# Delta rule scan: keys times state first, the difference on VectorE, then the inverse

### Which function is being tuned?

```python
a_mat = jnp.where(strict, jnp.einsum('bhnid,bhnjd->bhnij', k_beta, k) * decay, 0.0)
t_inv = lax.linalg.triangular_solve(eye + a_mat, eye, ...)
u = jnp.einsum('bhnij,bhnjd->bhnid', t_inv, v * beta[..., None])
w = jnp.einsum('bhnij,bhnjd->bhnid', t_inv, k_beta * jnp.exp(gc)[..., None])
...
def step(state, inp):
    v_new = u_c - jnp.einsum('bhid,bhde->bhie', w_c, state)
    o_c = jnp.einsum('bhid,bhde->bhie', q_c, state) + jnp.einsum('bhij,bhje->bhie', a_c, v_new)
    state = state * jnp.exp(gl_c)[..., None, None] + jnp.einsum('bhid,bhie->bhde', kt_c, v_new)
```

### Which lines change?

`kdec` and `wTneg` are gone, with the 4 operations on VectorE, the 32 matmul instructions (16 products) on TensorE and the 4 copies on ScalarE that made them. A scan step now takes keys times state (`key_states`), then four operations on VectorE that add -exp(gc) times this to the values (`v_left`), then the inverse times the result (`v_news`). Pieces of the sparse attention stand at other points between the steps. The place of `kdec` is fresh for ("zn", 0), the place of `wTneg` for ("xq", 0); each later fresh load up to ("xk", 2) moves to another place, and ("xk", 3) isn't fresh any more.

```diff
-FRESH = {("gb", 3): 6, ("mix", 3): 7, ("xq", 0): 8, ("xq", 1): 9, ("xq", 2): 10, ("xq", 3): 11, ("xk", 0): 12, ("xk", 1): 13,
-         ("xk", 2): 14, ("xk", 3): 15, ("ff", 8): 16, ("ff", 9): 17}
+FRESH = {("zn", 0): 6, ("gb", 3): 7, ("mix", 3): 8, ("xq", 0): 9, ("xq", 1): 10, ("xq", 2): 11, ("xq", 3): 12, ("xk", 0): 13,
+         ("xk", 1): 14, ("xk", 2): 15, ("ff", 8): 16, ("ff", 9): 17}
...
-        SLOT_AT = [RT + 8 * n for n in range(NRING)] + [BT + 8, BT + 16, BT, GT + 32, GT + 16, GT + 24, XT + 8, XT + 16,
+        SLOT_AT = [RT + 8 * n for n in range(NRING)] + [GT + 32, BT + 8, BT + 16, XT + 16, BT, GT + 16, GT + 24, XT + 8,
                                                         AT + 8, AT + 16, GT, GT + 8]
...
-            loads(("q", 0), ("gb", 3))
+            loads(("q", 0), ("zn", 0))
+            sp.wait_ge(win_ps, 3)
+            loads(("zn", 0), ("gb", 3))
             sp.wait_ge(v_tps, H)
             loads(("gb", 3), ("mix", 3))
             sp.wait_ge(vs_ps, 2)
             load(PLACE["mix", 3])
+            sp.wait_ge(x_ps, H * len(LEVELS))
+            load(PLACE["xq", 0])
+            sp.wait_ge(ks_ps, R - 1)
             sp.wait_ge(kq_ps, 1)
-            load(PLACE["xq", 0])
-            sp.wait_ge(wt_ps, H)
             load(PLACE["xq", 1])
             sp.wait_ge(st_ps, R - 1)
             load(PLACE["xq", 2])
+            sp.wait_ge(r_done, H * (R - 1))
+            load(PLACE["xq", 3])
             sp.wait_ge(v_ps, R)
-            loads(("xq", 3), ("xk", 2))
+            load(PLACE["xk", 0])
             sp.wait_ge(pt_ps, 4)
+            load(PLACE["xk", 1])
+            sp.wait_ge(ob_ps, 1)
             load(PLACE["xk", 2])
-            sp.wait_ge(ob_ps, 1)
             loads(("xk", 3), ("ff", 8))
...
-            for h in range(H):
-                pe.wait_ge(yi_done, 3 * H + h + 1)
-                for c in range(R):
-                    last = mm(pb[h][:, chunk(c)], kdec[:, h, chunk(c)], Yinv[:, h, chunk(c)], start=True, stop=True)
-                last.then_inc(wt_ps, 1)
...
+            def key_states(c):
+                pe.wait_ge(v_done, 2 * c)
                 for h in range(H):
+                    if h % 2 == 0:
+                        pe.wait_ge(st_done, 2 * (c - 1) + h // 2 + 1)
+                    last = mm(pb[(c + 1) % 2][:, head(h)], kvT[:, h, chunk(c)], state[:, h, :], start=True, stop=True)
+                last.then_inc(ks_ps, 1)
+
+            def v_news(c):
+                for h in range(H):
+                    if c == 0:
+                        pe.wait_ge(yi_done, 3 * H + h + 1)
+                        left = vnat[:, h, chunk(c)]
+                    else:
+                        pe.wait_ge(r_done, H * (c - 1) + h + 1)
+                        left = v_left[:, h, :]
+                    last = mm(pb[c % 2][:, head(h)], Yinv[:, h, chunk(c)], left, start=True, stop=True)
+                last.then_inc(v_ps, 1)
+
+            def states(c):
+                for h in range(H):
+                    if h % 2 == 0:
+                        pe.wait_ge(v_done, 2 * c + h // 2 + 1)
+                    last = mm(pb[2][:, head(h)], ktail[:, h, chunk(c)], vnew[:, h, :], start=True, stop=True)
+                last.then_inc(st_ps, 1)
...
+            v_news(0)
+            pe.wait_ge(cs_p, 2)
+            for g in range(2):
+                last = turn(pb[3][0:32, chunk(g)], pc[:, g, :], ident)
+            last.then_inc(ct_ps, 1)
+            turn_probs(0)
+            states(0)
+            key_states(1)
+            turn_probs(1)
+            v_news(1)
+            pe.wait_ge(ct_done, 1)
+            pe.wait_ge(pt_done, 1)
+            mm(ob, vcmp[0:N_CMP, :], pcT[0:N_CMP, :], start=True, stop=False)
+            states(1)
+            key_states(2)
+            branch(0, (0, 1))
+            v_news(2)
+            turn_probs(2)
+            states(2)
+            key_states(3)
             branch(0, (2, 3))
+            turn_probs(3)
+            v_news(3)
+            branch(1, (0, 1))
...
-            for h in range(H):
-                act.wait_ge(wt_ps, h + 1)
-                act.activation(wTneg[:, h, :], pb[h], ACT.Copy, scale=-1.0).then_inc(wt_done, 1)
             score_exp(3)
...
+            dve.tensor_scalar(egc, egc, -1.0, None, ALU.mult).then_inc(neg_done, 1)
             for h in range(H):
                 dve.wait_ge(k_ps, h + 1)
                 ps = units(pb[2 + h % 2])
-                dve.tensor_tensor(units(kdec[:, h, :]), ps, per_unit(egc, h), ALU.mult).then_inc(kn_done, 1)
                 dve.tensor_tensor(units(ktail[:, h, :]), ps, per_unit(etail, h), ALU.mult).then_inc(kn_done, 1)
...
             for c in range(R):
+                if c:
+                    dve.wait_ge(ks_ps, c)
+                    for h in range(H):
+                        dve.scalar_tensor_tensor(out=v_left[:, h, :], in0=pb[(c + 1) % 2][:, head(h)], scalar=egc[:, c * H + h:c * H + h + 1],
+                                                 in1=vnat[:, h, chunk(c)], op0=ALU.mult, op1=ALU.add).then_inc(r_done, 1)
                 dve.wait_ge(v_ps, c + 1)
```

More of the change, by code:

```diff
@@ L167, in build @@
         vnat = reg("vnat", [P, H, S], GT + 24)
-        kdec = reg("kdec", [P, H, S], GT + 32)
         XT = GT + 40
@@ L183, in build @@
         Zlast = reg("Zlast", [P, H, R, T], XT + 20)
-        wTneg = reg("wTneg", [P, H, S], XT + 16)
         state = reg("state", [P, H, HD], XT)
@@ L187, in build @@
         state_dec = reg("state_dec", [P, H, HD], XT + 4)
+        v_left = reg("v_left", [P, H, HD], XT + 6)
         xraw = reg("xraw", [P, KD, S], XT)
@@ L313, in build @@
         x_zero, diag_cut, blk_inv = sem("x_zero"), sem("diag_cut"), sem("blk_inv")
-        z_ps, zi_done, x_ps, xi_done, y_ps, yi_done, wt_ps, wt_done = (sem(k) for k in (
-            "z_ps", "zi_done", "x_ps", "xi_done", "y_ps", "yi_done", "wt_ps", "wt_done"))
+        z_ps, zi_done, x_ps, xi_done, y_ps, yi_done, ks_ps, r_done, neg_done = (sem(k) for k in (
+            "z_ps", "zi_done", "x_ps", "xi_done", "y_ps", "yi_done", "ks_ps", "r_done", "neg_done"))
         v_ps, v_done, st_ps, st_done, o_ps, osq_done, osq_ps, orn_done, oa_done = (sem(k) for k in (
@@ L578, in turn_keys @@
                     pe.wait_ge(l2_done, 1)
-                pe.wait_ge(*((gc_done, 1), (rln_done, H), (kn_done, 2), (kn_done, 4))[h])
+                pe.wait_ge(*((gc_done, 1), (rln_done, H), (kn_done, 1), (kn_done, 2))[h])
                 for c in range(R):
@@ L586, in turn_values @@
                     pe.wait_ge(kv_silu, 2)
-                pe.wait_ge(*((kn_done, 6), (kn_done, 8), (vn_done, 1), (vn_done, 2))[h])
+                pe.wait_ge(*((kn_done, 3), (kn_done, 4), (vn_done, 1), (vn_done, 2))[h])
                 for c in range(R):
@@ L803, in turn_probs @@
                 last.then_inc(pt_ps, 1)
-            def v_intra(c):
-                if c >= 2:
-                    pe.wait_ge(v_done, 2 * (c - 1))
+            def key_states(c):
+                pe.wait_ge(v_done, 2 * c)
                 for h in range(H):
-                    last = mm(pb[c % 2][:, head(h)], Yinv[:, h, chunk(c)], vnat[:, h, chunk(c)],
-                              start=h == 0, stop=c == 0 and h == H - 1)
-                return last
+                    if h % 2 == 0:
[18 more added lines that the diff above has]
+                last.then_inc(st_ps, 1)
             ob = pb[4][:, 0:2 * P]
@@ L862, in _ @@
             last.then_inc(o_ps, 1)
-            branch(1, range(R)).then_inc(ob_ps, 1)
+            branch(1, (2, 3)).then_inc(ob_ps, 1)
             pe.wait_ge(osq_done, 2)
@@ L1596, in _ @@
             masked(3)
+            dve.wait_ge(neg_done, 1)
             for c in range(R):
+                if c:
[3 more added lines that the diff above has]
+                                                 in1=vnat[:, h, chunk(c)], op0=ALU.mult, op1=ALU.add).then_inc(r_done, 1)
                 dve.wait_ge(v_ps, c + 1)
```

### What does the profiler show before the change?

The page is one execution under the profiler, slowest core; times in us unless marked ns, Lnnn a source line. Parts: engine busy times, 40 slices in busy tenths (PEclk is TensorE's granted clock), DMA queues, the critical chain, the costliest instruction groups (busy, mean ns, idle before and its releaser), DMA issues.

```text
span 347.2 us, 4579 instructions; the slowest of 8 cores (342.6 to 347.2 us)
## 1 busy us (share of the span) xinstructions
PE 315.8 (91%) x1886; PEld 193.0 (56%) x1886; DVE 165.1 (48%) x339; ACT 105.5 (30%) x188; POOL 38.0 (11%) x28
## 2 busy tenths in 40 slices
PE   8898999999999999639999998999998999998663
PEld 7667866665776665639798733337953433342110
DVE  1639999986557399978996333001301200020003
ACT  2514438456426104434451400134112200041000
POOL 0002522322205403000200000000000000000000
PEclk9999999999999999967999999999999999999998
DMA  6999560835569294996794999999999999999980
GB/s 109 374 361 333 193 244 1 309 122 194 224 190 341 98 348 149 291 322 238 243 299 146 292 316 331 348 347 345 332 345 332 352 320 321 338 355 344 334 314 32
DMA packets 14357, 93.96 MB, mean 271 GB/s; under 512 B 1600, under 2 KB 2112, under 8 KB 4352
## 3 DMA queue, kind: packets, MB, share of 16 engines
q1 hardware_dynamic: 13680, 89.74, 76.6%
q0 software_dynamic: 656, 3.93, 3.4%
HBM read 93.40 MB, written 0.26 MB: 270 GB/s over the span
## 4 chain that ended last, share of the span: by engine, by line
PE 70%; DVE 13%; DMA 12%; ACT 2%; issue 2%; DVEq 0%; SPq 0%; ACTq 0%
PE banks L514 15%; DMA slot<-ffn_down 9%; PE banks L966 8%; PE banks L485 7%; PE banks L487 6%; PE banks L486 6%; DMA xraw<-xT 3%; PE banks L971 3%; PE banks L918 2%; PE banks L902 2%; PE banks L948 2%; PE banks L724 2%; PE banks L554 1%; DVE diag L1450 1%; PE banks L703 1%
## 5 line engine op out<-in xcount | busy, mean ns | idle before, releaser
L485 PE MATMUL banks<-xh,wlo 128*128 128x512 f32 x112 | 44.8, 400 | 2.5 <-DVE xl L1265 1.4
L486 PE MATMUL banks<-xl,whi 128*128 128x512 f32 x112 | 43.7, 390 | 0.0
L487 PE MATMUL banks<-xh,whi 128*128 128x512 f32 x112 | 43.7, 390 | 0.0
L433 POOL TENSOR_TENSOR wlo<-slot,whi 128x1024 fp32r<-128x1024 f32 x11 | 27.5, 2497 | 69.0 <-ACT whi L1008 69.0
L966 PE MATMUL banks<-slot,xnT 128*64 128x512 f32 x128 | 28.9, 593 | 0.1
L986 PE MATMUL banks<-slot,hT 128*64 128x512 f32 x88 | 20.8, 601 | 8.0 <-DMA slot<-ffn_down 8.0
L1644 DVE BATCH_NORM_STATS2 small<-banks 128x6 f32<-128x512 f32 x3 | 2.1, 700 | 52.8 <-PE banks L986 30.3
L1295 DVE SCALAR_TENSOR_TENSOR kvT<-pads,cst,kvT 128x512 f32<-128x512 f32 x24 | 26.0, 1084 | 0.9
L485 PEld LDWEIGHTS banks<-xh,wlo 128*128 128x128 f32 x112 | 21.0, 188 | 9.7 <-issue 3.0
L487 PEld LDWEIGHTS banks<-xh,whi 128*128 128x128 f32 x112 | 21.0, 188 | 4.6
L486 PEld LDWEIGHTS banks<-xl,whi 128*128 128x128 f32 x112 | 21.0, 188 | 4.1
(11 more groups left out here) (329 smaller groups left out, 519.3 us busy)
## 6 DMA issues: line engine op xcount, KB each, us to landing
slot<-stream SPq DMA_DIRECT2D x48, 1024.0 KB, 11.0
slot<-ffn_main SPq DMA_DIRECT2D x16, 1024.0 KB, 20.5
slot<-ffn_down SPq DMA_DIRECT2D x11, 1024.0 KB, 31.9
slot<-ffn_rest SPq DMA_DIRECT2D x8, 768.0 KB, 21.7
slot<-stream SPq DMA_DIRECT2D x2, 512.0 KB, 8.2
xraw<-xT SPq DMA_DIRECT2D x2, 512.0 KB, 10.5
mT<-memT POOLq DMA_DIRECT2D x1, 1024.0 KB, 7.9
mN<-memN POOLq DMA_DIRECT2D x1, 1024.0 KB, 7.1
```

What stands on the lines that cost most here:

```text
L433: pool.tensor_tensor(wlo[:, n % 2, :], slots[at][:, (n % 2) * KD * P:(n % 2 + 1) * KD * P], whi[:, n % 2, :].bitcast(F32), ALU.subtract).t ...
L485: mm(ps, lo[:, c], xh[:, k, :], start=k == 0, stop=False)
L486: mm(ps, hi[:, c], xl[:, k, :], start=False, stop=False)
L487: last = mm(ps, hi[:, c], xh[:, k, :], start=False, stop=k == KD - 1)
```

### How fast was the old version?

| what | before |
|---|---|
| median of three runs | 349.48 us |
| the profiled execution: its time | 348.92 us |
| its span (core 0, the slowest; others 342.6 to 347.1) | 347.2 us |
| PE busy | 315.8 us (91%) |
| DVE busy | 165.1 us (48%) |
| ACT busy | 105.5 us (30%) |
| DMA moved | 93.96 MB, mean 271 GB/s |
| share of the chain that ended last | PE 70%, DVE 13%, DMA 12% |
| the last stretch of that chain in DMA `slot<-ffn_down` | 9.2% |

### What was expected?

It took the TensorE-VectorE exchange to bound the kernel around the scan and the transfers behind it. A release 5.6 us later plus 3.2 us for one more load put the end 8.8 us later: 358.0 us, range 354.3 to 361.0.

### What happened to the run time?

Run time went up by 2.7%.

The changed kernel took 359.47 us (median of four runs), the kernel before 349.63 us beside it; the ratio of the comparable runs is 1.0267, 95% interval 1.0238 to 1.0296: slower, by 9.3 us.

A forecast was written before the change was run, and what follows sets the result against it.

The forecast's parts named there:

- The removed products give almost nothing back.: Ahead of the scan: of the removed products' 3.73 us on TensorE almost none returns; VectorE's softmax runs until 179.6 us.
- the 0.2 us that I had given the scan: At the scan's start: the first vnew, at 179.79 us before, was to come about 0.2 us earlier.
- Each later step gains a round, 11.8 us from first to last `vnew` become 17.: In the scan's three later steps: four VectorE operations and an inverse product add about 1.9 us each; 11.8 becomes 17 us.
- TensorE's own delay costs nothing.: Behind the scan: TensorE is some 4 us late, which disappears in its waits for ffn_down.
- The load that waits for the scan is released 5.6 us later.: In the load list: xq1 waits for the last keys times state until 194.5 us; continuous loads had started at 188.9.
- One load more behind it costs 3.2 us.: In the transfers behind the release: 48 MB instead of 47 MB still to come, at 3.2 us each.
- the 8.8 us that I had added up for the last landing: At the last ffn_down load: it lands 5.6 + 3.2 = 8.8 us later than its 339.3 us before.

### Why was the prediction right, and where its terms were not?

The main cause: the end is set by the weight transfers, which from about 200 us run without a pause until the last ffn_down load, and the change lets them start their continuous stretch later, with one more load to come. The kernel's time rose by 9.3 us (8.3 to 10.3). The profile shows the cause: the last landing came 8.8 us later on average over the cores, 7.0 us of it a later release and 1.8 us the longer stretch behind it. A run shows it without any change of computation: with one wait added ahead of one load in the kernel before, the time rose by 1.6% (5.5 us). The load that waits is xq1. It lay over `kdec`, whose last readers were the removed products; now it lies over the keys, which the scan reads until its last product of keys and state.

*The removed products give almost nothing back.* Right. In the changed kernel the first product of the inverse and the values ended at 175.35 us on core 1, the slowest, but VectorE, busy with the softmax of the sparse attention without a gap, scaled it into the first `vnew` at 178.70 us; in the kernel before that was 179.79 us on core 0. Averaged over the cores it was 178.2 us in both kernels, so not even the 0.2 us that I had given the scan came back.

*Each later step gains a round, 11.8 us from first to last `vnew` become 17.* The mechanism was right, the size was not. With TensorE at full clock it is 16.0 us, 1.4 us for each of the three rounds where I had put 1.9. The four operations that were put at 0.35 us each took 1.13 us together, which is 0.8 us less over three rounds. But in the profiled execution only one core of eight had full clock. The granted clock fell to about 0.5, the lower of its two levels of 2.4 and 1.2 GHz, where TensorE had so little to do ahead of the scan (on core 1 it was busy for 2.2 of the 5 us before the fall), and the scan took 18.0 to 21.4 us. The prediction left this out. I had the profile page of the kernel before, where the clock falls in slices 17 and 18, just after TensorE was thinly loaded in slices 16 and 17, and didn't apply it to the hole that the change makes, where the removed products had been. Four extra products that nobody needs, put into this hole, kept the clock at 1.00 on all cores, the scan at 16.0 us, and made the changed kernel 0.7% (2.4 us) faster. The Trainium skill, "TensorE: Matmul & The Clock Gate", Part 1, says that the clock has two levels and is set by how busy TensorE has been recently; the traces agree, with 0.50 to 0.51 behind the hole on core 1 and 1.00 on all cores once it was filled; core 4, with the same 2.2 us busy in the hole, kept 1.00 without that.

*TensorE's own delay costs nothing.* Right: with ten products (4.48 us) put behind the scan of the kernel before, the ratio was 0.9978, not slower.

*The load that waits for the scan is released 5.6 us later.* It came 7.0 us later on average. At full clock, on core 4 and on every core once the four extra products were there, it stood 13.8 us behind the first `vnew` instead of 9.1, which is 4.7 us; the other 2.3 us are from the clock.

*One load more behind it costs 3.2 us.* I divided the whole stretch by its loads and took that as the price of one. In the profiled executions the stretch grew by 1.8 us only: 150.0 us for 47 MB before, 151.8 us for 48 MB after, on average over the cores. But that isn't the price of a load alone. The last 45 MB, the same loads in both kernels, took 140.4 us before and 139.8 us after, so about half of the missing 1.4 us lies far behind the release, and the other half right behind it: 9.6 us for 2 MB before, 12.0 us for 3 MB after. Moving one load back ahead of the wait gave 1.8 us (give or take 1.7) alone and 2.0 us (give or take 1.3) with TensorE kept busy by the time of the slowest core, and 3.0 and 2.9 us (give or take 1) by the average over the cores. So this term came out too large in the profile, while the runs leave its price open between about 2 and 3 us.

Right behind the release core 0 shows a large difference. Before, a single load (xq2) went out at 188.9 us, the next at 191.5; after, the first went out at 193.8 us and four more by 196.4. The windows of core 0, before and then after (busy us of each engine with the number of instructions, then granted clock, DMA share, GB/s):

```profile
core 0: us, PE busy (x) PEld busy (x) DVE busy (x) ACT busy (x) POOL busy (x), PEclk, DMA share, GB/s
185.00:190.00 5.00, 5.00 (x40) 4.47 (x39) 3.65 (x10) 0.60 (x1) 0.00 (x0) 1.00 0.10 16
190.00:195.00 5.00, 5.00 (x38) 4.77 (x38) 0.76 (x2) 2.48 (x5) 0.00 (x0) 1.00 0.88 269
```
```profile
core 0: us, PE busy (x) PEld busy (x) DVE busy (x) ACT busy (x) POOL busy (x), PEclk, DMA share, GB/s
190.00:195.00 5.00, 4.32 (x33) 3.76 (x32) 3.35 (x11) 0.60 (x1) 0.00 (x0) 1.00 0.14 21
195.00:200.00 5.00, 5.00 (x35) 4.28 (x33) 0.76 (x2) 3.12 (x6) 0.00 (x0) 1.00 0.93 377
```

In the first 6.2 us behind the release core 0 moved 1.4 MB before and 2.0 MB after. This isn't a property of the changed kernel as a whole. In it cores 0, 3, 4 and 7, each released before the other core of its pair (0 with 1, 2 with 3 and so on), moved 1.9 to 2.0 MB in that time, and cores 1, 2, 5 and 6 moved 1.2 to 1.3; the average of the eight is 1.5 MB before and 1.6 MB after. This was read from the traces, not tried.

So the 8.8 us that I had added up for the last landing are what it moved by, but through other terms: 2.3 us of clock that I hadn't seen, against 1.4 us less in the stretch behind the release and 0.9 us less in the scan at full clock. The forecast of 358.0 us was 8.5 us above the kernel before, and 9.3 us were measured. The direction and the mechanism were shown; the closeness of the number is partly luck. With the load moved back and the clock kept up together, the changed kernel was still 1.1% (4.0 us) slower than the kernel before. At full clock the release is 4.7 us later, and no run took that part away by itself.

### What carries over to other kernels?

When the end of a kernel is a long stretch of uninterrupted transfers, cost a change by the time at which that stretch can start and the bytes left then, and only afterwards by the engines: here 4.5 us of extra work on TensorE were free, and one later wait in the load list cost 5.5 us. A buffer freed by a change is worth most for the load that would otherwise head the list while it waits for the slowest computation; here the place of `kdec` went to a load that had gone out early anyway. And when work is taken off TensorE while another engine holds the path, look at the hole it leaves: here four products that nobody needs gave 2.4 us, and the sixteen saved ones next to nothing.

### What did the runs show of the hardware?

The clock fell without a long pause. In the hole on core 1 TensorE's longest pauses were 1.2 us (175.35 to 176.53 and 177.98 to 179.18 us), with short work between; the clock was back at 1.00 only after about 14 us of scan steps, in which TensorE was busy for 4.4 to 4.9 of every 5 us. Whether a core fell wasn't fixed by the program: in one execution of the changed kernel seven cores fell and core 4 didn't, and in an execution on another chip all eight did. The fall lasted from about 3 to 14 us, and first to last `vnew` took 17.2 to 21.4 us with it.

Transfers run faster while a neighbour stands still. In 195 to 200 us of the execution after, cores 0 and 1 moved 377 and 0 GB/s, cores 2 and 3 146 and 413, cores 4 and 5 426 and 182, cores 6 and 7 134 and 433; once all had started, the long stretch stayed at or below 357 on the slowest core until its last full slice. The Trainium skill, "HBM Reference", Specifications (TRN2), says that the two cores of a domain share its bandwidth, about 358 GB/s each with both streaming and about 425 for one alone; the trace agrees, with 315 to 357 in the long stretch and up to 433 beside a slow neighbour. Near the end core 1 shows both rates: 355 GB/s from 339.6 us until core 0 had its last load at 344.7 us, and 416 GB/s for the 3.9 us after that. A late core didn't get its delay back by this: core 1, released last at 197.8 us, took 151.8 us from there to its last landing, which is the average of the eight.
